# Weight sums of a seven-product stage kept in memory, token work moved from GpSimd to VectorE, and squares summed by matmuls

## The chip, the cores and the metric

One core of a Trainium2 chip runs the program. The metric is device time in microseconds (us). The kernel before was timed three times: 3203.62, 3208.31 and 3211.22 us, median 3208.31. The profile comes from one further execution of it, and every number read from the trace belongs to that execution.

## The reference

The program is one layer of a decoder for a prompt of 2048 tokens and 32 sample tokens (8 sequences of 4), with one set of weights. All 2080 tokens pass through the projections together.

```
h = rmsnorm(x, norm_mix_pre);  z = h @ w_in
m = (sigmoid(gate_a) * (A @ w_branch_a) + sigmoid(gate_b) * (B @ w_branch_b)) @ w_out
x = x + rmsnorm(m, norm_mix_post)
u, g = split(rmsnorm(x, norm_ffn_pre) @ w_ffn_in)          # 1024 -> 2 x 2816
c = conv_b + sum over j of conv_w[j] * up[:, j:j + L]      # up: two earlier rows, then u
f = (gelu(c, tanh) * g) @ w_ffn_out;  x = x + rmsnorm(f, norm_ffn_post)
```

A is a gated linear attention (4 heads, in chunks), B a windowed attention with sinks. `rmsnorm(x, w) = x * rsqrt(mean(x*x) + 1e-6) * w`. All is float32. The change touches the product with `w_ffn_in`, the taps `c`, and the mean of squares for the norm in front of them.

## The kernel before

Tokens stand along the free axis, features along the 128 partitions. The engines run stages one after another: the first norm and projection (0 to 497 us), the two attentions (to about 1045), samples and merge (to about 1360), `project_out_phase` named `mix` (the product with `w_out`, its norm, the residual and the mean of squares for the next norm, to 1639), `ffn_in_phase` (to 2667), and `project_out_phase` named `out` (the product with `w_ffn_out`). Within a stage each engine has its own program, written out by hand; an engine takes its instructions strictly in that order and waits on semaphores. SP issues the DMAs of these stages.

**Split products.** A float32 product is made of three: each operand is cut into a high part (ScalarE copies it into the type fp32r) and a low part (VectorE subtracts the high part from the whole), and TensorE multiplies high by high, high by low and low by high. The class `Pairs` holds this for the FFN input stage: `split_hi` (L442) and `split_lo` (L446) cut weights, `x_high` (L496) and `x_low` (L502) cut tokens.

**Seven products.** The stage takes weights two tiles at a time (one tile of `u`, the tile of `g` that gates it, each 128 columns wide and cut in two halves along the 1024 features: a11, a12, a21, a22), and tokens in two half blocks of 348 or 346 columns. From sums of weight parts and sums of token parts it makes seven products instead of eight, in four banks, and adds them into the four results. A product is 12 matmuls (L519 to L521). Four of the seven weight operands are sums, which GpSimd forms (`sum_weights`, L428, tile `pair_sum`):

```
for i, (x, y, op) in enumerate(((a11, a21, ALU.subtract), (a21, a22, ALU.add), (a22, s[:, 0], ALU.subtract),
                                (a12, s[:, 2], ALU.subtract))):
```

Of the seven token operands four are loaded and scaled by the norm (`scale`, L475) and overwritten with differences (`turn`, L486, GpSimd). GpSimd also makes the low parts of three token operands (`POOL_LOW`), VectorE those of the other four.

**Turns and passes.** There are three passes over the tokens (696, 692, 692 of them), and in each pass 22 turns, one for each pair of tiles: 66 turns. In turn n TensorE makes the products of n, while ScalarE and VectorE cut the weights of turn n + 1 and work up what the products give. VectorE's order within a turn (`body`) is: the three taps of the turn before (L2145, L2147, L2149, result `conv`), split 0, the gate of the turn before (gelu times `g`, L2156), split 1, the sum `u2` (L2167, called `u_ffn` in rows), split 2, the sum `v` (L2175) with the second column half of `g` (L2179), splits 3 and 4, the sum of the second half of `up` (L2188), split 5, the first half of `g` (L2198), split 6. ScalarE copies the first product out (`copy_p1`, L2089, tile `p_ffn`), applies the gelu (L2101), reads the fifth bank (L2096), and makes the high parts between these. TensorE's sixth product waits for `v`, its second for the sum of L2188 of the turn before. GpSimd, besides the weight sums, copies the two columns that the taps reach back to (`head`, L2253, and `keep`, L2242).

The weights of a turn (two tiles, 1 MiB, `pair_raw`, two slots) are loaded by SP two turns ahead; the slot must have been split. The last turn of a pass loads and cuts the first weights again for the next pass; there, too, the tokens of the next pass are cut: one `x_low` behind a split.

**The mix stage.** `project_out_phase` takes five token blocks of 416 columns, each in 8 units of 24 matmuls (L137 to L139). The norm of a block is worked off during the units of the next one; after the last block it stands by itself. For the mean of squares of the new residual ScalarE squares eight tiles in place (`square_x`), GpSimd adds them in three steps (`moments`, L1927, L1929, L1933), and one matmul with ones (`sums_x`, L1967) sums over the partitions into the bank SUMS; ScalarE takes the root, VectorE inverts it (L1880). In the last block VectorE scales the tokens of the first pass in units 2 to 5, and GpSimd makes the four differences behind its last sum of the block.

**The first stage.** GpSimd helps with the norm of the first token blocks (L253) and is then at its end until the attentions, where it sets buffers (L812).

## Time and profile before

| what | value |
|---|---|
| median of three runs | 3208.31 us |
| the profiled execution | 3204.5 us |
| its span in the trace | 3202.7 us |
| TensorE matmul busy (PE) | 2882.5 us, 90% |
| VectorE busy (DVE) | 1916.8 us, 60% |
| ScalarE busy (ACT) | 1163.8 us, 36% |
| GpSimd busy (POOL) | 844.3 us, 26% |

Times are in microseconds from the start of the span, and durations of single operations are in microseconds or, where a view says so, nanoseconds. A row gives the line of the kernel, the engine, the operation, the tile written and the tiles read. A share over the whole span is a mean over stages with different limits; what stands beside an operation in its own stage is read from a timeline of that stretch. In brackets a timeline gives the idle time of the engine ahead of an operation, and what ended it. Matmuls overlap one another, so a matmul's duration holds a tail that the next one covers.

### The profile page before, as it was taken

What the parts mean: (1) busy time and instruction counts of PE and PEld (TensorE: products, weight loads), DVE (VectorE), ACT (ScalarE), POOL (GpSimd) and SP (SyncE); (2) the same over time, 40 slices, a digit from 0 to 9 for tenths busy, and PEclk for the clock granted to TensorE, in tenths of its full rate; (3) what the DMA queues carried; (4) which work ended last, traced back from release to release, by engine and by line L of the source; (5) the groups of instructions that cost most, each with busy time, mean ns of one, the idle gap of its engine ahead of it and who ended that gap; (6) DMA issues with size and microseconds to landing.
All of it is one profiled execution on the core that took longest, in us unless ns stands there. A gap on an engine that the chain in (4) does not pass through costs nothing. (4 is left out here: it accounts for less than half of the span.)

```text
span 3202.7 us, 46842 instructions
## 1 busy us (share of the span) xinstructions
PE 2882.5 (90%) x16214; PEld 2749.9 (86%) x16214; DVE 1916.8 (60%) x2599; ACT 1163.8 (36%) x2078; POOL 844.3 (26%) x763
## 2 busy tenths in 40 slices
PE   4899998999999869989739997999879997999997
PEld 3899997888888769979739996899879997999997
DVE  6200003666666552247679999899989994545453
ACT  4211113444444332245434433334334443443432
POOL 5100001111111102224474446544554440000000
PEclk8999999999999969989869998999989998999999
DMA  4121213333233265445513221322222224543442
GB/s 139 52 74 65 74 68 93 94 88 90 87 92 96 78 214 169 139 162 182 202 43 135 105 96 72 131 90 103 84 75 99 94 92 149 173 161 123 143 147 82
DMA packets 221443, 356.80 MB, mean 111 GB/s; under 512 B 21600, under 2 KB 177824, under 8 KB 221344
## 3 DMA queue, kind: packets, MB, share of 16 engines
q1 hardware_dynamic: 221360, 355.75, 33.0%
q8 instruction: 45, 0.74, 0.1%
q14 instruction: 38, 0.31, 0.0%
HBM read 259.50 MB, written 97.34 MB: 111 GB/s over the span
## 5 line engine op out<-in xcount | busy, mean ns | idle before, releaser
L519 PE MATMUL bank<-x_hi_ffn,pair_hi_ffn 128*128 128x346 f32 (+1 forms) x1848 | 608.9, 329 | 105.6 <-DVE v_ffn L2175 89.4
L520 PE MATMUL bank<-x_hi_ffn,pair_lo_ffn 128*128 128x346 f32 (+1 forms) x1848 | 602.1, 326 | 0.0
L521 PE MATMUL bank<-x_lo_ffn,pair_hi_ffn 128*128 128x346 f32 (+1 forms) x1848 | 601.1, 325 | 0.0
L137 PE MATMUL bank<-h_hi_sb,w_hi_sb 128*128 128x416 f32 x1400 | 512.3, 366 | 16.2 <-POOL h_lo_sb L253 15.3
L139 PE MATMUL bank<-h_lo_sb,w_hi_sb 128*128 128x416 f32 x1400 | 495.1, 354 | 0.0
L138 PE MATMUL bank<-h_hi_sb,w_lo_sb 128*128 128x416 f32 x1400 | 493.1, 352 | 0.0
L519 PEld LDWEIGHTS bank<-x_hi_ffn,pair_hi_ffn 128*128 128x128 f32 x1848 | 356.0, 193 | 124.5 <-DVE v_ffn L2175 57.8
L520 PEld LDWEIGHTS bank<-x_hi_ffn,pair_lo_ffn 128*128 128x128 f32 x1848 | 355.1, 192 | 0.0
L521 PEld LDWEIGHTS bank<-x_lo_ffn,pair_hi_ffn 128*128 128x128 f32 x1848 | 354.7, 192 | 0.0
L137 PE MATMUL bank<-src_hi_out,w_hi_out 128*128 128x416 f32 x880 | 311.0, 353 | 19.1 <-ACT w_hi_out L1770 18.3
L446 DVE TENSOR_TENSOR pair_lo_ffn<-pair_sum_ffn,pair_hi_ffn 128x512 fp32r<-128x512 f32 x264 | 308.3, 1168 | 6.6 <-ACT pair_hi_ffn L442 2.5
L139 PE MATMUL bank<-src_lo_out,w_hi_out 128*128 128x416 f32 x880 | 311.6, 354 | 0.0
L138 PE MATMUL bank<-src_hi_out,w_lo_out 128*128 128x416 f32 x880 | 308.2, 350 | 0.0
L137 PEld LDWEIGHTS bank<-h_hi_sb,w_hi_sb 128*128 128x128 f32 x1400 | 265.5, 190 | 31.3 <-issue 27.7
L138 PEld LDWEIGHTS bank<-h_hi_sb,w_lo_sb 128*128 128x128 f32 x1400 | 265.9, 190 | 10.5 <-issue 7.4
L341 DVE TENSOR_TENSOR w_lo_sb<-w_raw_sb,w_hi_sb 128x1024 fp32r<-128x1024 f32 x43 | 53.6, 1250 | 363.1 <-ACT w_hi_sb L337 363.0
L139 PEld LDWEIGHTS bank<-h_lo_sb,w_hi_sb 128*128 128x128 f32 x1400 | 264.8, 189 | 3.0
L428 POOL TENSOR_TENSOR pair_sum_ffn<-pair_raw 128x512 f32<-128x512 f32 x132 | 196.8, 1492 | 256.7 <-DVE pair_lo_ffn L446 200.1
L442 ACT ACTIVATE pair_hi_ffn<-pair_sum_ffn 128x512 fp32r<-128x512 f32 x264 | 158.1, 624 | 207.7 <-PE bank L521 196.6
L560 ACT ACTIVATE z_stage_sb<-bank 128x416 f32<-128x416 f32 x165 | 84.8, 514 | 378.5 <-PE bank L139 377.9
L446 DVE TENSOR_TENSOR pair_lo_ffn<-pair_raw,pair_hi_ffn 128x512 fp32r<-128x512 f32 x198 | 201.6, 1019 | 6.7 <-ACT pair_hi_ffn L442 6.3
L428 POOL TENSOR_TENSOR pair_sum_ffn<-pair_raw,pair_sum_ffn 128x512 f32<-128x512 f32 x132 | 186.7, 1414 | 40.8 <-DVE pair_lo_ffn L446 39.4
(289 smaller groups left out, 5000.1 us busy)
## 6 DMA issues: line engine op xcount, KB each, us to landing
pair_raw<-w_ffn_in SPq DMA_DIRECT2D x66, 1024.0 KB, 4.9
z<-z_stage_sb SPq DMA_DIRECT2D x175, 208.0 KB, 1.9
w_raw_out<-w_ffn_out SPq DMA_DIRECT2D x60, 512.0 KB, 3.6
src_raw_out<-act SPq DMA_DIRECT2D x55, 416.0 KB, 4.0
w_raw_sb<-w_in SPq DMA_DIRECT2D x35, 512.0 KB, 4.0
gates_mrg<-z SPq DMA_DIRECT2D x80, 208.0 KB, 2.5
w_raw_mix<-w_out SPq DMA_DIRECT2D x25, 512.0 KB, 3.8
x_pre_sb<-xT SPq DMA_DIRECT2D x10, 832.0 KB, 6.1
```

What stands on the lines that cost most here:

```text
L137: pe.matmul(out, w_hi, x_hi, start=first, stop=False)
L138: pe.matmul(out, w_lo, x_hi, start=False, stop=False)
L139: return pe.matmul(out, w_hi, x_lo, start=False, stop=last)
L341: self.nc.vector.tensor_tensor(self.lo[slot][:], self.raw[slot][:], self.hi[slot][:].bitcast(F32), ALU.subtract).then_inc(self.lo_ready.se ...
L428: self.nc.gpsimd.tensor_tensor(s[:, i], x, y, op).then_inc(self.summed.sem, 1)
L442: self.nc.scalar.activation(self.w_hi[:, q], self.weights(slot, q), ACT.Copy).then_inc(self.w_hi_ready.sem, 1)
L446: self.nc.vector.tensor_tensor(self.w_lo[:, q], self.weights(slot, q), self.w_hi[:, q].bitcast(F32), ALU.subtract).then_inc(self.w_lo_read ...
L519: pe.matmul(out, w_hi, x_hi, start=k == 0 and q < 4, stop=False, skip_group_check=True)
L520: pe.matmul(out, w_lo, x_hi, start=False, stop=False, skip_group_check=True)
L521: last = pe.matmul(out, w_hi, x_lo, start=False, stop=k == 3, skip_group_check=True)
L560: nc.scalar.activation(stage[s][:], bank[:, :TB], ACT.Copy).then_inc(psum_read.sem, 1)
```

## The change

1. **Weight sums.** A new function `sum_weights` runs on GpSimd in the first stage, behind its last work on the norm: for each of the 22 pairs of tiles it loads the four parts (1 MiB) by a DMA on GpSimd's own queue into a buffer of the norm, forms the four sums in place, and stores them to a new array `w_ffn_sums` in device memory. The host lays out `w_ffn_in` by parts. In the FFN input stage a load now brings seven operands (three raw parts and four sums, 1.75 MiB, two DMAs), and GpSimd's sums in each turn are gone.
2. **Weights kept over a pass boundary.** The weights of a pass's last turn are those of the next pass's first: the pair of tiles in turn i of pass p is (i - p) modulo 22, and 64 loads take the place of 66. In the last turn of a pass the engines cut tokens only.
3. **Token work.** All seven low parts and the four differences are VectorE's. The scaling is in turns 12 to 15 and the differences in 16 to 19; in the last block of the mix stage the scaling is in units 0 to 3 and the differences in 4 to 7.
4. **Middle tap.** The tap on the row itself with the bias goes from VectorE's tensor_scalar to a ScalarE activation (`tap2`), whose scale and bias GpSimd copies for each turn (`tap`).
5. **Squares.** `moments` is gone. `parts_x` (unit 6 of the next block) sums the eight squared tiles by eight matmuls with 32 columns of ones, each of a group of four to its own 32 rows of SUMS, accumulated twice; ScalarE copies the bank (`copy_parts`), and a matmul with a matrix `mean` of 1/(32 x 1024) (unit 7) completes the sum.
6. **Code form.** A class `Turn` carries the numbers of a turn; more turns are written out ahead of and behind the loop.

On VectorE, the last turn of the first pass of the FFN input stage. `pair_lo_ffn` is the low part of a weight operand, `x_lo_ffn` that of a token operand, `conv_ffn` the taps and gate, `u_ffn` and `v_ffn` the sums. Before:

```order
L2145 TENSOR_SCALAR conv_ffn<-up_ffn,taps_ffn 128x696
L2147 SCALAR_TENSOR_TENSOR conv_ffn<-up_ffn,taps_ffn,conv_ffn 128x696
L2149 SCALAR_TENSOR_TENSOR conv_ffn<-up_ffn,taps_ffn,conv_ffn 128x696
L446 TENSOR_TENSOR pair_lo_ffn<-pair_raw,pair_hi_ffn 128x512
L502 TENSOR_TENSOR x_lo_ffn<-x_raw,x_hi_ffn 128x4x346
L2156 TENSOR_TENSOR conv_ffn<-conv_ffn,g_ffn 128x696
L446 TENSOR_TENSOR pair_lo_ffn<-pair_sum_ffn,pair_hi_ffn 128x512
L502 TENSOR_TENSOR x_lo_ffn<-x_raw,x_hi_ffn 128x4x346
L2167 TENSOR_TENSOR u_ffn<-p_ffn,bank 128x348
L446 TENSOR_TENSOR pair_lo_ffn<-pair_sum_ffn,pair_hi_ffn 128x512
L2175 TENSOR_TENSOR v_ffn<-u_ffn,bank 128x348
```

The same turn after the change, up to the same sum:

```order
L2199 SCALAR_TENSOR_TENSOR conv_ffn<-up_ffn,taps_ffn,conv_ffn 128x696
L2201 SCALAR_TENSOR_TENSOR conv_ffn<-up_ffn,taps_ffn,conv_ffn 128x696
L482 TENSOR_TENSOR x_lo_ffn<-x_raw,x_hi_ffn 128x4x346
L2209 TENSOR_TENSOR conv_ffn<-conv_ffn,g_ffn 128x696
L482 TENSOR_TENSOR x_lo_ffn<-x_raw,x_hi_ffn 128x4x346
L2220 TENSOR_TENSOR u_ffn<-p_ffn,bank 128x348
L482 TENSOR_TENSOR x_lo_ffn<-x_raw,x_hi_ffn 128x4x346
L2228 TENSOR_TENSOR v_ffn<-u_ffn,bank 128x348
```

Ahead of `v` stood three taps, three weight splits and two token low parts; now two taps and three token low parts.

On GpSimd, the first rows of the FFN input stage. `pair_sum_ffn` are the weight sums, `kept_ffn` and `up_ffn` the columns that the taps reach back to. Before:

```order
L428 TENSOR_TENSOR pair_sum_ffn<-pair_raw 128x512 x2
L428 TENSOR_TENSOR pair_sum_ffn<-pair_raw,pair_sum_ffn 128x512 x2
L502 TENSOR_TENSOR x_lo_ffn<-x_raw,x_hi_ffn 128x1392 x3
L2261 MEMSET kept_ffn 128x396
L428 TENSOR_TENSOR pair_sum_ffn<-pair_raw 128x512 x2
L428 TENSOR_TENSOR pair_sum_ffn<-pair_raw,pair_sum_ffn 128x512 x2
L2253 COPY up_ffn<-kept_ffn 128x2
```

After, on the same engine, the first rows of the stage:

```order
L2316 MEMSET kept_ffn 128x396
L2306 COPY up_ffn<-kept_ffn 128x2
L2314 COPY tap_ffn<-taps_ffn 128x2
L2295 COPY kept_ffn<-up_ffn 128x2
L2306 COPY up_ffn<-kept_ffn 128x2
```

What is left in a turn are copies of two columns; one of them, `tap_ffn`, is new.

On GpSimd in the first stage, behind its last work on the norm (L253), where the engine before had nothing up to the next stage. `x_pre_sb` is a buffer of the norm. After:

```order
L253 TENSOR_TENSOR h_lo_sb<-h_pre_sb,h_hi_sb 128x2x416 x2
L521 DMA x_pre_sb<-w_ffn_in 128x2048 x2
L533 TENSOR_TENSOR x_pre_sb<-x_pre_sb 128x512 x4
L535 DMA w_ffn_sums<-x_pre_sb 128x2048
L521 DMA x_pre_sb<-w_ffn_in 128x2048
L533 TENSOR_TENSOR x_pre_sb<-x_pre_sb 128x512 x4
L535 DMA w_ffn_sums<-x_pre_sb 128x2048
```

A load, four sums and a store make one group, and a load waits for the store from the same buffer two groups before.

The diff, cut to its core:

```diff
-            self.nc.gpsimd.tensor_tensor(s[:, i], x, y, op).then_inc(self.summed.sem, 1)
...
+        for to, src in ((slice(0, 3), self.w_src[one(turn.j), :, 0:3]), (slice(3, 7), self.sum_src[one(turn.j)])):
+            sp.dma_start(self.w_raw[turn.w_slot][:, to].rearrange("p q k c -> p q (k c)"), src.rearrange("o p q c -> p (o q) c")
+                         ).then_inc(self.w_in[turn.w_slot].sem, 16)
+    def split_hi(self, act, turn, q):
+        came = self.w_in[turn.w_slot]
+        act.wait_ge(came.sem, came.count((turn.w_pair + 1) * 32))
+        if (due := self.product.count(7 * (turn.n - 1) + (q + 1))) is not None:
             act.wait_ge(self.product.sem, due)
-        self.nc.scalar.activation(self.w_hi[:, q], self.weights(slot, q), ACT.Copy).then_inc(self.w_hi_ready.sem, 1)
+        self.nc.scalar.activation(self.w_hi[:, q], self.w_raw[turn.w_slot][:, self.PART[q]], ACT.Copy).then_inc(self.w_hi_ready.sem, 1)
...
-        self.nc.gpsimd.tensor_tensor(x[out], x[a], x[b], ALU.subtract).then_inc(self.x_turned.sem, 1)
+            dve.wait_ge(self.x_turned.sem, self.x_turned.count(4 * p + (1, 1, 3)[step - 1]))
+        self.nc.vector.tensor_tensor(x[out], x[a], x[b], ALU.subtract).then_inc(self.x_turned.sem, 1)
...
+def sum_weights(pg, pool, buffers):
+    nc, S = pg.nc, pg
+    src, dst = pg.dram["w_ffn_in"], pg.dram["w_ffn_sums"]
+    came, kept = [S["sum_in_even"], S["sum_in_odd"]], [S["sum_stored_even"], S["sum_stored_odd"]]
+    done = S["sum_step"]
+    def load(j):
+        if j >= 2:
+            pool.wait_ge(kept[j % 2].sem, kept[j % 2].count(j // 2 * 16))
+        pool.dma_start(buffers[j % 2], src[j]).then_inc(came[j % 2].sem, 16)
+    load(0)
+    for j in range(KF):
+        if j + 1 < KF:
+            load(j + 1)
+        w = buffers[j % 2]
+        pool.wait_ge(came[j % 2].sem, came[j % 2].count((j // 2 + 1) * 16))
+        for step, (out, a, b, op) in enumerate(((0, 0, 3, ALU.subtract), (3, 3, 2, ALU.add), (2, 2, 0, ALU.subtract),
+                                                (1, 1, 2, ALU.subtract))):
+            if step:
+                pool.wait_ge(done.sem, done.count(4 * j + step))
+            nc.gpsimd.tensor_tensor(w[:, out], w[:, a], w[:, b], op).then_inc(done.sem, 1)
+        pool.wait_ge(done.sem, done.count(4 * j + 4))
+        pool.dma_start(dst[j], w).then_inc(kept[j % 2].sem, 16)
...
+        at = pairs.count * p + i
+        weights = at - p
+        self.slot, self.w_slot = at % 2, weights % 2
+        if t is None:
+            self.i, self.n, self.m, self.pair, self.w_pair = i, at, weights, at // 2, weights // 2
+            self.j = (i - p) % pairs.count
...
+            def copy_parts(b):
+                act.wait_ge(S["x_parts_full"].sem, S["x_parts_full"].count(b + 1))
+                copy(parts[:], SUMS[:, :TB]).then_inc(S["x_parts_copied"].sem, 1)
             def root_x(b):
                 act.wait_ge(S["x_sums_full"].sem, S["x_sums_full"].count(b + 1))
-                nc.scalar.activation(ahead.rstd[:, tokens(b)], SUMS[:, :TB], ACT.Sqrt, bias=eps[:], scale=1.0 / D
-                                     ).then_inc(S["x_rooted"].sem, 1)
+                nc.scalar.activation(ahead.rstd[:, tokens(b)], SUMS[:, :TB], ACT.Sqrt, bias=eps[:]).then_inc(S["x_rooted"].sem, 1)
...
-                    if ahead is not None and tail and 2 <= un < 6:
-                        ahead.scale(dve, 0, un - 2)
+                    if ahead is not None and tail:
+                        (ahead.scale if un < 4 else ahead.turn)(dve, 0, un % 4)
...
-            def moments(b):
-                pool.wait_ge(S["x_squared"].sem, S["x_squared"].count(b + 1))
-                g.tensor_tensor(yn[:, 0:4], yn[:, 0:4], yn[:, 4:8], ALU.add).then_inc(S["moment_added"].sem, 1)
...
+            def parts_x(b):
+                pe.wait_ge(S["x_squared"].sem, S["x_squared"].count(b + 1))
+                pe.wait_ge(S["y_rooted"].sem, S["y_rooted"].count(b + 1))
+                for n in range(NT):
+                    rows = slice(32 * (n % 4), 32 * (n % 4) + 32)
+                    last = nc.tensor.matmul(SUMS[rows, :TB], ones[:, 0:32], yn[:, n], start=n < 4, stop=n >= 4,
+                                            tile_position=(0, 32 * (n % 4)), skip_group_check=True)
+                last.then_inc(S["x_parts_full"].sem, 1)
             def sums_x(b):
-                pe.wait_ge(S["moment_added"].sem, S["moment_added"].count((b + 1) * 3))
-                pe.wait_ge(S["y_rooted"].sem, S["y_rooted"].count(b + 1))
-                nc.tensor.matmul(SUMS[:, :TB], ones[:], moment[:], start=True, stop=True).then_inc(S["x_sums_full"].sem, 1)
+                pe.wait_ge(S["x_parts_copied"].sem, S["x_parts_copied"].count(b + 1))
+                nc.tensor.matmul(SUMS[:, :TB], mean[:], parts[:], start=True, stop=True).then_inc(S["x_sums_full"].sem, 1)
...
-                        if ahead is not None and un == U - 1 and not first(b):
-                            sums_x(b - 1)
+                        if ahead is not None and un >= U - 2 and not first(b):
+                            (parts_x if un == U - 2 else sums_x)(b - 1)
...
+                if turn is not None and not (turn.first and turn.n > 0) and (new := turn.ahead(2)) is not None:
+                    pairs.load(sp, new)
...
+            def tap2(turn):
+                columns = conv_columns(turn.p)
...
+                nc.scalar.activation(conv[turn.slot][:, 0:columns], up[:, 2:2 + columns], ACT.Identity, bias=tap[:, 1:2],
+                                     scale=tap[:, 0:1]).then_inc(S["tap2_done"].sem, 1)
...
-                v.tensor_scalar(out, up[:, 2:2 + columns], tap(2), tap(3), ALU.mult, ALU.add).then_inc(S["tap2_done"].sem, 1)
...
+                    if turn.last and turn.p < LAST_PASS:
+                        pairs.x_high(act, turn.p + 1, q)
+                    elif not turn.last:
...
+                    if turn.known and turn.p < LAST_PASS and SCALE_AT <= turn.i < SCALE_AT + 8:
+                        step = turn.i - SCALE_AT
+                        (pairs.scale if step < 4 else pairs.turn)(dve, turn.p + 1, step % 4)
...
+                nc.gpsimd.tensor_copy(tap[:], taps[:, one(turn.j), 2:4].rearrange("p o c -> p (o c)")).then_inc(S["tap_set"].sem, 1)
...
-                    if isinstance(j, int) and j >= KF - 2 and p < LAST_PASS:
-                        for step in range(2):
-                            pairs.turn(pool, p + 1, 2 * (j - (KF - 2)) + step)
-                    if isinstance(j, int) and j == KF - 1 and p < LAST_PASS:
-                        for q in pairs.POOL_LOW:
-                            pairs.x_low(pool, p + 1, q)
...
+SCRATCH = {"w_ffn_sums": (KF, P, 4, 4 * P), "z": (N_Z, P, T), "o": (8, P, T), "merged": (KD, P, T), "x1": (KD, P, T), "act": (KF, P, T)}
```

## Rows read from the trace of the kernel before

**Rows 1.** The page's busy tenths of 40 slices; PEclk is the granted clock

```profile
PE   4899998999999869989739997999879997999997
...
DVE  6200003666666552247679999899989994545453
...
PEclk8999999999999969989869998999989998999999
```

**Rows 2.** Instructions of L2089: count, ns least/median/most, first and last start

```profile
L2089 ACT ACTIVATE p_ffn<-bank x66: 436/462/465, 1653.9 to 2647.1; 128x346 f32<-128x346 f32 x44, 128x348 f32<-128x348 f32 x22
```

**Rows 3.** Timeline of ScalarE, 1804 to 1833 us: start, duration, then the operation

```profile
1804.35 0.46 ACT L2089 ACTIVATE p_ffn<-bank 128x348 f32<-128x348 f32 x1 [1.28 <-PE bank L521]
...
1817.73 0.46 ACT L2089 ACTIVATE p_ffn<-bank 128x348 f32<-128x348 f32 x1 [1.28 <-PE bank L521]
...
1821.08 0.79 ACT L2101 ACTIVATE conv_ffn<-conv_ffn 128x696 f32<-128x696 f32 x1 [2.36 <-DVE conv_ffn L2149]
...
1831.97 0.46 ACT L2089 ACTIVATE p_ffn<-bank 128x348 f32<-128x348 f32 x1 [1.28 <-PE bank L521]
```

**Rows 4.** Waits of TensorE, 1675 to 2658 us: us in total, times, longest

```profile
PE bank L519 <- DVE v_ffn L2175: 85.6, 52, 12.3
```

**Rows 5.** Timeline of VectorE, 1816 to 1826 us

```profile
1819.02 0.94 DVE L2147 SCALAR_TENSOR_TENSOR conv_ffn<-up_ffn,taps_ffn,conv_ffn 128x696 f32<-128x696 f32 x1
...
1820.96 0.68 DVE L446 TENSOR_TENSOR pair_lo_ffn<-pair_raw,pair_hi_ffn 128x512 fp32r<-128x512 f32 x1
1821.89 0.88 DVE L2156 TENSOR_TENSOR conv_ffn<-conv_ffn,g_ffn 128x696 f32<-128x696 f32 x1 [0.25 <-ACT conv_ffn L2101]
...
1823.72 1.65 DVE L446 TENSOR_TENSOR pair_lo_ffn<-pair_sum_ffn,pair_hi_ffn 128x512 fp32r<-128x512 f32 x1
1825.29 0.50 DVE L2175 TENSOR_TENSOR v_ffn<-u_ffn,bank 128x348 f32<-128x348 f32 x1
```

**Rows 6.** Timeline of GpSimd, the same stretch

```profile
1823.52 1.30 POOL L428 TENSOR_TENSOR pair_sum_ffn<-pair_raw 128x512 f32<-128x512 f32 x1 [1.83 <-DVE pair_lo_ffn L446]
```

**Rows 7.** Timeline of ScalarE around the first pass boundary

```profile
1947.93 0.46 ACT L2089 ACTIVATE p_ffn<-bank 128x348 f32<-128x348 f32 x1 [1.28 <-PE bank L521]
...
2020.19 0.46 ACT L2089 ACTIVATE p_ffn<-bank 128x346 f32<-128x346 f32 x1 [1.22 <-PE bank L521]
```

**Rows 8.** Timeline of VectorE at the same boundary: low parts of a token operand

```profile
1972.69 1.60 DVE L502 TENSOR_TENSOR x_lo_ffn<-x_raw,x_hi_ffn 128x1384 fp32r<-128x1384 f32 x1
...
1981.55 4.50 DVE L502 TENSOR_TENSOR x_lo_ffn<-x_raw,x_hi_ffn 128x1384 fp32r<-128x1384 f32 x1
```

**Rows 9.** Timeline of ScalarE at the start of the FFN input stage

```profile
1678.60 0.46 ACT L2089 ACTIVATE p_ffn<-bank 128x348 f32<-128x348 f32 x1 [1.20 <-PE bank L521]
```

**Rows 10.** Tile `pair_raw`: who reads it (ns least/median/most), and its loads

```profile
L428 POOL TENSOR_TENSOR pair_sum_ffn<-pair_raw x132: 1262/1417/2152, 1639.5 to 2628.8; 128x512 f32<-128x512 f32 x132
...
DMA to landing us min/median/max: 4.7/4.9/12.7
```

**Rows 11.** Timeline of GpSimd, 100 to 503 us

```profile
501.95 0.52 POOL L812 MEMSET k_window_sb<- 128x512 f32 x1 [395.61 <-POOLq L576]
```

**Rows 12.** Timeline of TensorE, 600 to 606 us: full and half width

```profile
603.22 1.09 PE L1111 MATMUL bank<-ident_sb,probs_sb 128*128 128x128 f32 x8 [0.16 <-DVE probs_sb L984]
604.24 1.09 PE L1168 MATMUL bank<-v_tokens_sb,k_end_turned_sb 128*64 128x128 f32 x16
```

**Rows 13.** Timeline of TensorE, 1448 to 1451 us: a float32 matmul, two passes

```profile
1449.34 0.86 PE L1967 MATMUL bank<-moment_mix,ones_mix 128*128 128x416 f32 x2
```

**Rows 14.** Timeline of TensorE in the last block of the mix stage

```profile
1567.48 0.71 PE L137 MATMUL bank<-src_hi_mix,w_hi_mix 128*128 128x416 f32 x1 [9.69 <-DVE w_lo_mix L1853]
```

**Rows 15.** Timeline of VectorE behind the last matmul of the mix stage

```profile
1609.44 9.70 DVE L1869 SCALAR_TENSOR_TENSOR y_normed_mix<-y_mix,norm_w_mix,rstd_mix 128x416 f32<-128x416 f32 x4
...
1621.06 2.33 DVE L1869 SCALAR_TENSOR_TENSOR y_normed_mix<-y_mix,norm_w_mix,rstd_mix 128x416 f32<-128x416 f32 x4
```

**Rows 16.** Timeline of GpSimd in the same stretch

```profile
1627.09 3.68 POOL L1927 TENSOR_TENSOR y_normed_mix<-y_normed_mix 128x1664 f32<-128x1664 f32 x1 [8.95 <-ACT y_normed_mix L1807]
```

More of the change, by code:

```diff
@@ new lines, in sum_weights @@
+def sum_weights(pg, pool, buffers):
[20 more added lines that the diff above has]
+        pool.dma_start(dst[j], w).then_inc(kept[j % 2].sem, 16)
+    for i in range(2):
+        pool.wait_ge(kept[i].sem, kept[i].count(KF // 2 * 16))
@@ L1743, in body @@
                         ahead.load_x(sp, 0)
-                        for n in range(2):
-                            ahead.load(sp, n, n // 2, n % 2, n)
+                        for i in range(2):
+                            ahead.load(sp, Turn(ahead, 0, i))
                     if first(b) and un + 2 < KK:
@@ L1949, in _ @@
             each_last(pool, NB, body)
-            if ahead is not None:
-                for step in range(4):
-                    ahead.turn(pool, 0, step)
-                moments(NB - 1)
         @block.tensor
@@ L2128, in _ @@
-            gelu(LAST_PASS, TOTAL - 1, TOTAL // 2 - 1, 1, KF - 1)
+            turns(act, body)
         @block.vector
```

446 lines of the change are left out of this document (214 added, 232 removed).

## The prediction

> **What bounds the kernel now.** I read the page first, its 40 slices of 80 us: TensorE stands at 9 tenths in most, yet in the FFN input stage (the seven products, slices 21 to 34) it dips to 3 at the start and to 7 at three later places, and VectorE is at 8 and 9 there throughout [rows 1]. A slice cannot say what a change in that one stage is worth, so I measured it in turns. ScalarE copies the first product out once a turn, 66 times; first start to last start is 2647.1 - 1653.9 = 993.2 us for 65 turns, 15.28 us each [rows 2]. The starts themselves show two kinds of turn, 1804.35 to 1817.73 (13.38 us) and 1817.73 to 1831.97 (14.24 us) [rows 3]. The shorter has no wait of TensorE in it: 13.38 us is what 84 matmuls take back to back. So 65 x (15.28 - 13.38) = 123.5 us of the stage is not matmul work. The view of waits says on what: 52 waits on VectorE's `v` sum, 85.6 us, the longest 12.3 us [rows 4].
>
> Why is `v` late? VectorE's own rows have the answer. The same split of 128x512 takes 0.68 us at 1820.96 and 1.65 us at 1823.72, directly ahead of `v` [rows 5], and GpSimd's weight sum of 1.30 us starts at 1823.52 [rows 6]. A VectorE operation that meets a GpSimd one in time is stretched; alone it is not. At a pass boundary it is far worse: three turns take 2020.19 - 1947.93 = 72.3 us instead of 40.1 [rows 7], and the low part of a token block costs 4.50 us where it costs 1.60 us alone [rows 8].
>
> **The change part by part, FFN input stage.** Removed from GpSimd in this stage: four weight sums a turn, 264 in all, and the three low parts and four differences per pass. What stays there is copies of two columns. Moved to VectorE: three low parts and four differences per pass boundary at 1.60 us each. Taken from VectorE: the middle tap (it goes to ScalarE, as one pass over the row like the gelu's 0.79 us [rows 3]).
>
> A turn of VectorE is then 7 splits x 0.68 + 2 taps x 0.94 + a gate of 0.88 + 5 sums x 0.50 = 10.0 us [rows 5], against 13.38 us of TensorE. Does `v` come in time? I count from the start of the copy of product 1. The previous turn's taps can end at 1.6 (the last split of the turn before and the tap on ScalarE are both over before 0; 2 x 0.94 lie between). Then split 0 to 2.3, gelu on ScalarE to 2.45, gate to 3.4, split 1 to 4.1, `u2` to 4.6, split 2 to 5.3. Product 4 ends at 3 x 1.91 = 5.73 (a product is 13.38 / 7 = 1.91 us), so `v` is done at 6.3; TensorE wants it at 4 x 1.91 = 7.64. Slack 1.3 us: the wait goes, and what is late next is TensorE itself.
>
> At a boundary the weights in the last turn of a pass are kept for the first of the next, so seven splits vanish and seven low parts stand in their place. Three of them lie ahead of `v`: 3 x (1.60 - 0.68) = 2.8 us against a slack of 1.3, so 1.5 us late; the two after the sixth product delay the last sum, and so TensorE's second product of the next turn, by another 1 us. I take 2.5 us per boundary, 5 us for both. The eight turns that carry a scaling or a difference put one more operation of this length behind `v`, 1.60 us [rows 8]; that is within the 3.4 us that a turn leaves free.
>
> The first turn takes 1678.60 - 1653.93 = 24.7 us now [rows 2, 9]. VectorE must make all 14 low parts before it reaches `v`: 7 x (0.68 + 1.60) = 16 us, and TensorE sits idle before the sixth product; in that slice its granted clock is 6 tenths of full speed, between its two levels, 2.4 and 1.2 GHz [rows 1]. I leave 2.3 us of its 11.3 us of excess. Gain of the stage: 123.5 - 5 - 2.3 = 116 us.
>
> Cover that could go: each turn now loads 1.75 MiB instead of 1. One MiB lands in 4.9 us at the median [rows 10], so 8.6 us, and it is issued a turn, 13.4 us, before ScalarE wants it. Nothing waits.
>
> **First stage.** GpSimd is idle for 395.6 us up to 501.95 [rows 11], that is from 106.4, and TensorE works through all of it. The 22 weight groups go there. They cannot stretch VectorE, which stands at 0 to 2 tenths in those slices [rows 1]. One group: four sums, each after the other, 4 x 1.42 + handovers = 5.9 us [rows 10]; the load of the next group waits until the store before it has landed. No row shows a transfer issued by GpSimd. The nearest are SP's: lower bound 4.7 us for the store and nothing for its issue, 10.6 us a group, end near 344. Upper bound: each store takes the slowest 12.7 us and an issue another 0.8, 19.4 us a group, end near 538, which puts 41 us on the path. I take the median, 4.9, with 1 us for each of two issues: 12.8 us, end near 393, hidden with 100 us to spare.
> The Trainium skill (DMA: Bandwidth & Descriptors, section SWDGE vs HWDGE vs iDMA) says that GpSimd writes the descriptors of its own transfers into SBUF itself, and the section Bandwidth has 6.15 us for 1 MB issued there; by that figure a group is some 14 us, an estimate, and the end is near 420. No run here shows it, and it would still be hidden.
>
> **The mixer's output stage.** Per token block, eight matmuls of 32 output columns, each group at its own quarter of the bank, replace three GpSimd sums (hidden behind matmuls in the four steady blocks, so nothing is gained there). No row has 32 columns. The nearest: sixteen of half width take 1.09 us where eight of full width take 1.09 us [rows 12], so two column halves run side by side. A full fp32 matmul of 416 columns is 0.86 us with its tail [rows 13]. If four quarters overlap, eight cost two, 1.7 us; if none do, 6.9 us; below nothing is excluded, TensorE issues them in its own stream. I take 1.9, near the half-width row: 4 x 1.9 = 7.6 us.
> The Trainium skill (TensorE: Matmul & The Clock Gate, section Part 3: Packing small matmuls) gives 2.38 times for three column tiles of a 512-wide matmul; by that figure the eight would be 8 x 0.86 / 2.38 = 2.9 us, an estimate, and the sum 4 us higher. The half-width rows here show a factor of two for two tiles.
>
> In the last block TensorE already stands 9.69 us for weights queued behind the prefetch [rows 14]. The prefetch grows by 1.5 MiB, at most 7.4 us at 4.9 us each; the scaling also moves ahead of the unit's split. Against it, GpSimd's sums no longer stretch VectorE there. Bounds 0 and 8; I take 2.
>
> After the last matmul of this stage nothing hides anything. The four norm steps of one half take 9.70 us from 1609.44; GpSimd's differences end at 1618.14 (8.95 us ahead of its next, at 1627.09); the other half, from 1621.06, takes 2.33 us [rows 15, 16]. So 7.4 us go, since the differences are now made in the units before. The three GpSimd sums take 3.68 us and then each half of the one before [rows 16], 6.4 us; in their place come the eight matmuls at no better than half speed (twice 1.7), and the copy takes the place of the handovers: 3 us go. Together -10.4 us, and if the quarters do not overlap, -1.
>
> **The sum.** -116 + 7.6 + 2 - 10.4 = -117 us. The profiled execution took 3204.5 us (span 3202.7 and 1.8 around it), so 3087.5. It lies 3.8 us under the median of 3208.31, the footing on which the new time will stand: 3091.
>
> **Rivals.**
> (a) The wait for `v` stays. The chain of a turn now crosses from ScalarE to VectorE, back and back again, and any missed step of it eats the slack of 1.3 us. For it: `v` is reached in VectorE's strict order behind the gate. Against: the 13.38 us turns exist now with more on VectorE. If the ordinary turns stay at 14.24 us, 58 x 0.86 = 50 us are lost again: 3141; half of them, 3116.
> (b) The weight sums overrun the first stage: upper bound above, 41 us: 3132. For it: no row prices those transfers. Against: it needs every one as slow as the slowest of 66.
> (c) The quarter matmuls run one after another: 4 x 5 + 9 = 29 us: 3120. Against: the half-width row [rows 12].
> (d) Slower than before: the weight loads become the bound. They are issued when the slot's last split is done, so a load that takes longer than a turn stretches the turn to its own length. Before, a turn averages 15.28 us, and the other stages hardly differ in sum; the change loses from the point where a load of 1.75 MiB needs more than 15.3 us, 8.7 us per MiB. At the slowest, 12.7 us per MiB [rows 10], a turn would be 22.2 us and the kernel 3208 + 65 x 6.9 = 3657. Against: the median is 4.9.
>
> **How the numbers follow.** Forecast 3091: 0.66. (a) 0.11, (b) 0.10, (c) 0.08, (d) 0.04, and 0.01 that the new transfers swallow the gain exactly. The forecast's own range is 3077 to 3106: boundaries of 0 to 6 us each, the tail's 0 to 8, a first turn that gains 5 to 11. The range goes up to 3132 so as to take in (b), (c) and half of (a). Faster by over 0.2% (about the least that this kernel's runs can tell from no change, 6 us): 0.94; within it 0.01; slower 0.05.
>
> **What would show it.** Right: starts of the copy of product 1 about 13.4 us apart in all three passes, no wait of TensorE on `v` in ordinary turns, every VectorE split near 0.68 us, GpSimd's last store landed before 450 us, the eight quarter matmuls inside 2 us, and under 30 us between the stage's last matmul and the next stage. Wrong: turns at 14 us with splits at 0.68 (then the chain, not the stretching, was the cause), TensorE's first stage ending after 500 us, or ScalarE waiting on weight loads.

## The result: 3069.47 us, 4.3% faster, and below the forecast range

The changed kernel takes 3069.47 us (median of four runs, 3068.38 to 3073.08) against 3206.44 us before: a ratio of 0.9573, 95% interval 0.9557 to 0.959. The forecast was 3091 us with a range down to 3077. Its sign held, and the wait on `v` went as forecast; the mix stage came out otherwise. The gain was 137 us where 117 were forecast, and the measured time lies 7.5 us under the range.

The profiled execution of the changed kernel took 3068.4 us (span 3066.5). Its page, in the 40 slices that [rows 1] showed of before:

```profile
PE   4899998999999977989977999999999998999997
...
DVE  6300002666666654225667788778877764544453
...
POOL 5555300111111101212220000000011110010100
...
PEclk9999999999999978999997999999999998999999
```

The FFN input stage (slices 22 to 33 here) has lost its three later dips and keeps one of 7 tenths at its start, VectorE fell from 8 and 9 tenths there to 6 to 8, and GpSimd's work now stands in the first five slices. The starts of the copy of product 1, the waits of TensorE in the stage, and all weight splits of VectorE:

```profile
L2134 ACT ACTIVATE p_ffn<-bank x66: 434/462/465, 1641.4 to 2512.6; 128x346 f32<-128x346 f32 x44, 128x348 f32<-128x348 f32 x22
```

```profile
PE bank L495 <- DVE v_ffn L2228: 0.9, 2, 0.5
```

```profile
L428 DVE TENSOR_TENSOR pair_lo_ffn<-pair_raw,pair_hi_ffn x448: 675/686/717, 1629.6 to 2511.4; 128x512 fp32r<-128x512 f32 x150
```

A turn is 871.2 / 65 = 13.40 us, where [rows 2] gave 15.28. The 85.6 us of waits on `v` [rows 4] are 0.9, both counted behind the first turn, and no split is longer than 0.717 us, where 1.65 stood [rows 5]. GpSimd's weight groups in the first stage:

```profile
106.57 1.27 POOL L521 DMA_DIRECT2D x_pre_sb<-w_ffn_in  x2
112.51 6.27 POOL L533 TENSOR_TENSOR x_pre_sb<-x_pre_sb 128x512 f32<-128x512 f32 x4 [4.68 <-DMA x_pre_sb<-w_ffn_in]
119.08 0.58 POOL L535 DMA_DIRECT2D w_ffn_sums<-x_pre_sb  x1 [0.30 <-POOL x_pre_sb L533]
123.59 0.53 POOL L521 DMA_DIRECT2D x_pre_sb<-w_ffn_in  x1 [3.93 <-DMA w_ffn_sums<-x_pre_sb]
...
502.25 0.52 POOL L856 MEMSET k_window_sb<- 128x512 f32 x1 [149.38 <-POOLq L617]
```

Load, sums and store follow each other as forecast, and 149 us are left at the end.

Where the 136 us between the two profiled executions are, by the starts of the same operations in both traces:

| stretch | forecast | measured |
|---|---|---|
| 65 turns, first to last copy of product 1 | -116 | 993.2 to 871.2: -122.0 |
| mix stage, its first matmul to its fourth sum of x | +9.6 | 225.0 to 225.4: +0.4 |
| from there to the last sum of x | -10.4 | 36.8 to 26.1: -10.6 |
| last sum of x to first copy | none | 20.0 to 17.9: -2.0 |
| behind the last turn | none | -1.7 |
| all before the mix stage | none | -0.4 |

The second row scatters: in eight profiles of the changed kernel and of the versions below that leave the quarter matmuls and this stage's loads as they are, the stretch takes 224.5 to 227.2 us.

### The profile page after: what moved, and what is told of

It is laid out like the page before. It is cut to its first block and busy times, and to the rows that moved or that the text cites. A ratio compares the mean times of both kernels' runs of the same rounds, so it can differ in the third digit from the quotient of the medians.

```text
span 3066.5 us, 46307 instructions
## 1 busy us (share of the span) xinstructions
PE 2860.5 (93%) x16294; PEld 2736.0 (89%) x16294; DVE 1666.7 (54%) x2541; ACT 1225.2 (40%) x2135; POOL 512.6 (17%) x661
## 5 line engine op out<-in xcount | busy, mean ns | idle before, releaser
L495 PE MATMUL bank<-x_hi_ffn,pair_hi_ffn 128*128 128x346 f32 (+1 forms) x1848 | 596.0, 322 | 11.2 <-DVE x_lo_ffn L482 7.3
L496 PE MATMUL bank<-x_hi_ffn,pair_lo_ffn 128*128 128x346 f32 (+1 forms) x1848 | 595.7, 322 | 0.0
L424 ACT ACTIVATE pair_hi_ffn<-pair_raw 128x512 fp32r<-128x512 f32 x448 | 280.7, 628 | 272.9 <-PE bank L497 269.8
L428 DVE TENSOR_TENSOR pair_lo_ffn<-pair_raw,pair_hi_ffn 128x512 fp32r<-128x512 f32 x448 | 307.0, 688 | 78.0 <-ACT pair_hi_ffn L424 64.4
L137 PEld LDWEIGHTS bank<-src_hi_out,w_hi_out 128*128 128x128 f32 x880 | 166.0, 189 | 21.0 <-issue 20.1
L138 PEld LDWEIGHTS bank<-src_hi_out,w_lo_out 128*128 128x128 f32 x880 | 166.2, 189 | 3.1 <-issue 0.2
L139 PEld LDWEIGHTS bank<-src_lo_out,w_hi_out 128*128 128x128 f32 x880 | 165.8, 188 | 1.1
```

Of the source, the lines that this page charges most:

```text
L137: pe.matmul(out, w_hi, x_hi, start=first, stop=False)
L138: pe.matmul(out, w_lo, x_hi, start=False, stop=False)
L139: return pe.matmul(out, w_hi, x_lo, start=False, stop=last)
L424: self.nc.scalar.activation(self.w_hi[:, q], self.w_raw[turn.w_slot][:, self.PART[q]], ACT.Copy).then_inc(self.w_hi_ready.sem, 1)
L428: self.nc.vector.tensor_tensor(self.w_lo[:, q], self.w_raw[turn.w_slot][:, self.PART[q]], self.w_hi[:, q].bitcast(F32), ALU.subtract).then ...
L495: pe.matmul(out, w_hi, x_hi, start=k == 0 and q < 4, stop=False, skip_group_check=True)
```

## The experiments

**The wait on `v`: one cause or two?** The forecast put it down to VectorE's splits being stretched by GpSimd. Five runs take this apart. The first adds GpSimd work that nobody waits for:

```diff
+            def idle_sums(turn):
+                for i, q in enumerate((1, 3, 2, 5)):
...
+                    nc.gpsimd.tensor_tensor(idle_out[:], idle_in, idle_in, ALU.subtract).then_inc(S["idle_done"].sem, 1)
```

> The changed kernel, with four subtractions of 128x512 on GpSimd in every turn of the FFN input stage, timed by the same steps of VectorE as the weight sums of before, from data that is not needed into a tile that nobody reads. Theory (VectorE is stretched where a GpSimd operation meets it): ordinary turns go from 13.38 us back to 14.1 to 14.3, the split ahead of the v sum is again 1.65 us where it meets one, TensorE waits on v again by 50 to 85 us in all, the kernel takes about 3069 + 65 x 0.85 = 3125 us. Rival (VectorE simply had too much to do, or the parts waited for GpSimd's sums): nobody waits for these subtractions and VectorE's own work is unchanged, so turns stay at 13.4 and the kernel at 3070.

Measured 3081.74 us (ratio to before 0.9604, 0.9588 to 0.962). Ordinary turns stayed at 13.35 to 13.39 (two took 13.5 and 13.6), although the split ahead of `v` is stretched:

```profile
1802.13 1.04 POOL L2328 TENSOR_TENSOR idle_out_ffn<-x_rstd 128x512 f32<-128x512 f32 x1 [1.44 <-DVE pair_lo_ffn L428]
```

```profile
1802.43 1.28 DVE L428 TENSOR_TENSOR pair_lo_ffn<-pair_raw,pair_hi_ffn 128x512 fp32r<-128x512 f32 x1
```

Of the 12 us more, 10 lie in the first turn (19.1, where the changed kernel has 14.1) and the boundaries; in the profiled execution another 3.6 lie ahead of the mix stage, where the two kernels do not differ. My theory fell in this form: stretching alone does not bring the wait back.

The other side, the kernel before with the weight sums alone taken from memory:

```diff
-            pairs.sum_weights(pool, 0, 0, 0)
...
-                        pairs.sum_weights(pool, n + 1, pair + slot, 1 - slot)
...
+                sum_weights(pg, pool, [x[:].rearrange("p k t -> p (k t)")[:, 0:16 * P].rearrange("p (q c) -> p q c", q=4) for x in norm.x])
```

> The kernel before, with the weight sums alone taken from memory (formed in the first stage, loads of 1.75 MiB); token work on GpSimd, three taps on VectorE, weights cut again at pass boundaries and GpSimd's sums of squares stay as before. GpSimd also makes one copy of two columns a turn that is not used. Theory (stretching): ordinary turns fall to 13.4, TensorE's wait on v falls from 85.6 to under 15 us, and what stays is the pass boundaries and the first turn; about 3206 - 60 to 75 = 3130 to 3146 us. Rival (VectorE's three taps and its own load set the turn): turns stay near 14.2 and the time above 3190.

Measured 3125.11 us (0.9739, 0.9722 to 0.9755), better than expected. Ordinary turns are 13.35 to 13.39 with three taps on VectorE; behind the first turn the wait on `v` is left at the two boundaries only, three turns at each:

```profile
PE bank L503 <- DVE v_ffn L2192: 30.7, 6, 9.4
```

The tap alone goes back to VectorE:

```diff
-            def tap2(turn):
...
+                v.tensor_scalar(out, up[:, 2:2 + columns], by(2), by(3), ALU.mult, ALU.add).then_inc(S["tap2_done"].sem, 1)
```

> The changed kernel with the middle tap back on VectorE. Its 0.63 us lie ahead of v in every turn. Theory (v has 1.3 us of slack): turns stay at 13.38 us, the kernel at 3068 to 3075. Rival (the chain from ScalarE to VectorE and back has no slack): 0.3 to 0.6 us a turn, 20 to 40 us more.

Measured 3071.46 us (0.9575, 0.9559 to 0.9591), turns 13.35 to 13.39: the tap alone costs nothing that can be told. Then both at once, the edits of the first and the third together, with two different operands for GpSimd:

> The changed kernel with both at once: four unread subtractions on GpSimd a turn (two different operands, as the weight sums had) and the middle tap on VectorE. Each alone left the ordinary turns at 13.39 us. Theory (v had 1.3 us of slack after the change; the tap's 0.63 and a split held for 1 us by GpSimd fit in one at a time, not together): turns of 13.7 to 14.3 us, TensorE waits on v in most of them, 3069 + 25 to 55 us. Rival (what made v late before was that the weights' high and low parts waited for the sums themselves, not the shared time): turns stay at 13.4 us, 3070 to 3085.

Measured 3142.58 us (0.9797, 0.9782 to 0.9812). The turns of before are back, 13.8 to 14.3 in most, 14.8 to 15.3 where VectorE also scales or forms differences. TensorE's wait, and the place in GpSimd's and VectorE's timelines:

```profile
PE bank L495 <- DVE v_ffn L2223: 44.9, 61, 2.3
```

```profile
1801.04 1.78 POOL L2321 TENSOR_TENSOR idle_out_ffn<-x_rstd 128x512 f32<-128x512 f32 x1 [0.16 <-POOL idle_out_ffn L2321]
...
1809.72 1.29 POOL L2321 TENSOR_TENSOR idle_out_ffn<-x_rstd 128x512 f32<-128x512 f32 x1 [1.44 <-DVE pair_lo_ffn L428]
```

```profile
1800.97 0.69 DVE L428 TENSOR_TENSOR pair_lo_ffn<-pair_raw,pair_hi_ffn 128x512 fp32r<-128x512 f32 x1
...
1803.50 1.62 DVE L2192 TENSOR_SCALAR conv_ffn<-up_ffn,taps_ffn 128x696 f32<-128x696 f32 x1
...
1809.99 1.57 DVE L428 TENSOR_TENSOR pair_lo_ffn<-pair_raw,pair_hi_ffn 128x512 fp32r<-128x512 f32 x1
1811.49 0.50 DVE L2223 TENSOR_TENSOR v_ffn<-u_ffn,bank 128x348 f32<-128x348 f32 x1
```

Read the pairs. GpSimd starts at 1809.72 and ends at 1811.01; the split that starts at 1809.99 ends at 1811.56, 0.55 us behind GpSimd's end. At 1800.97 the split is first: it takes its 0.69 us, and GpSimd's operation, 1.29 us alone, takes 1.78. So it is no slowing in proportion: whoever starts second is held until the first ends. In all 103 cases of this run in which a split starts during such a subtraction, 0.3 us or more ahead of its end, the split ends 0.54 to 0.55 us behind that end. The Trainium skill (SBUF — State Buffer, section SBUF: two separate sides) describes a port pair that VectorE and GpSimd share as an exclusive lock, held for a whole instruction; these rows agree.

One thing differs from the kernel before: the tap itself is held here in 59 of 66 turns (the 1.62 us above, 0.63 alone), there in 10; there it was mostly the split ahead of the taps that was held.

Since this run also had the longer operation on GpSimd, one more run left the tap on ScalarE:

> The changed kernel with four unread subtractions on GpSimd a turn, now of two different operands (1.3 us each, as in the run with both, where one of the same operand took 1.04), and the middle tap left on ScalarE. It separates the tap from the length of GpSimd's operation. Theory (v's slack of 1.3 us takes one hold of 1 us): turns stay at 13.4 us, 3080 to 3088 us. Rival (it was the longer operation, not the tap, that made the turns 14.0): turns of 13.8 to 14.1, 3110 to 3140.

Measured 3100.53 us (0.9663, 0.9647 to 0.968), above what the theory gave. The turns say why: 13.35 to 13.40 in the ordinary turns of the first two passes and up to 13.5 in the third, but 14.2 to 14.7 in the seven turns ahead of each boundary, where VectorE also scales and forms differences, and 20 in the first turn (19 in the first run). So the theory holds for the turn it was made for: the holds alone fit in the slack, the holds and a tap do not, the holds and a scaling or a difference do not either. The rows give the slack: in the changed kernel `v` ends 6.3 us behind the start of the copy, after VectorE has waited some 0.5 us for product 4; in the kernel before, the turns of 13.39 and 13.41 us with the latest `v` had it at 7.22 and 7.24. So about 1.5 us more of VectorE's time fit ahead of `v`; a hold is 0.9 us (1.57 less 0.69), the tap 0.63 and its handover 0.16.

**Token work back on GpSimd.**

```diff
-        self.nc.vector.tensor_tensor(x[out], x[a], x[b], ALU.subtract).then_inc(self.x_turned.sem, 1)
+        self.nc.gpsimd.tensor_tensor(x[out], x[a], x[b], ALU.subtract).then_inc(self.x_turned.sem, 1)
...
+        ready, ops = (self.x_lo_pool_ready, self.nc.gpsimd) if q in self.POOL_LOW else (self.x_lo_ready, self.nc.vector)
```

> The changed kernel with three low parts per pass and the four token differences back on GpSimd (in the last two turns of a pass and behind the last block of the mix stage). Theory (stretching): the norm steps behind the last block take 9.7 us again beside the differences (7 us more at that end), the first turn and the boundaries grow by 5 to 10 us each: 3069 + 25 to 35 = about 3098. Rival (the boundary is set by how many operations VectorE has, which are fewer here): boundaries get shorter, the kernel stays within 3060 to 3075.

Measured 3109.29 us (0.9689, 0.9673 to 0.9705): 40 us more. The first boundary takes 55.5 us in its three turns (18.96, 17.52, 19.04) and the second 56.6, where the changed kernel takes 41.0, and the norm steps behind the last block are held as before:

```profile
1611.07 9.74 DVE L1927 SCALAR_TENSOR_TENSOR y_normed_mix<-y_mix,norm_w_mix,rstd_mix 128x416 f32<-128x416 f32 x4
...
1622.73 2.33 DVE L1927 SCALAR_TENSOR_TENSOR y_normed_mix<-y_mix,norm_w_mix,rstd_mix 128x416 f32<-128x416 f32 x4
```

**Weights cut again at the boundary.**

```diff
-        weights = at - p
+        weights = at
```

> The changed kernel with the weights of a pass's first turn loaded and cut again at the boundary (66 loads, 64 before). In the last turn of a pass VectorE then has seven splits and seven token low parts, 16 us with its sums and taps on top, against a turn of 13.4 us. Theory (VectorE's own count sets the boundary): the two turns at a boundary grow by 6 to 9 us in all, 12 to 18 us for both: 3069 + 12 to 18. Rival (the splits fill idle time of VectorE, since a turn leaves 3.4 us and the next one as much): 3069 to 3074.

Measured 3078.51 us (0.9597, 0.9582 to 0.9612), 9 us more, less than expected: the two turns of a boundary take 16.63 and 16.09 instead of 14.39 and 13.26.

**The mix stage.** First the sums of squares back on GpSimd:

```diff
-            def parts_x(b):
...
+            def moments(b):
...
+                nc.tensor.matmul(SUMS[:, :TB], ones[:], moment[:], start=True, stop=True).then_inc(S["x_sums_full"].sem, 1)
```

> The changed kernel with the sums of squares back on GpSimd (three additions a block, one matmul). Theory (a quarter-matmul sum costs a steady block about 1 us net, because the block's own time moves by whole microseconds with the granted clock, mean of eight blocks so far 45.1 us against 44.0 with GpSimd's sums; the end of the stage loses the 3.2 us that the matmuls gained): three blocks 1 us shorter each, the last block longer by 0 to 3 us since GpSimd's additions meet VectorE's scaling there, the end 3.2 us longer: 3069 + 0 to 4 us. Rival (the forecast's pricing, 1.9 us in each of four blocks): 7.6 us saved, 3.2 lost, 3065 us.

Measured 3075.07 us (0.9588, 0.9575 to 0.9601), 5.6 us slower, more than the theory or its rival gave. Steady blocks are 44.4 us; the last block is 60.75 (57.70 with the matmuls) and the end 30.7 (26.1), so the end loses 4.5 us and not the 3.2 that I had counted. The last block, first in the kernel before, then here, from one sum to the next:

```profile
1538.07 0.86 PE L1967 MATMUL bank<-moment_mix,ones_mix 128*128 128x416 f32 x2
...
1597.21 0.86 PE L1967 MATMUL bank<-moment_mix,ones_mix 128*128 128x416 f32 x2
```

```profile
1538.77 0.86 PE L2009 MATMUL bank<-moment_mix,ones_mix 128*128 128x416 f32 x2
...
1599.52 0.86 PE L2009 MATMUL bank<-moment_mix,ones_mix 128*128 128x416 f32 x2
```

Then the matmuls twice, and at full width:

```diff
-                for n in range(NT):
+                for n in (*range(NT), *range(NT)):
```

> The changed kernel with the eight quarter matmuls of each block issued twice (the second eight start the sum anew). Theory (each eight cost TensorE 1.53 us at full clock and the block's time then moves with the granted clock): 1.5 us a block on average over the three steady blocks, with single blocks 1 us off either way, and 2.9 us at the end where the granted clock is low; about 3069 + 6 to 10 us. Rival (the eight fill time in which TensorE would otherwise run or wait at the low clock, so they cost almost nothing): 3069 + 3, the end alone.

Measured 3078.32 us (0.9597, 0.9584 to 0.961), 8.8 us more. The sum is what the theory said, its pieces are not: the end takes 27.85 us (26.1 with one set), 1.7 more and not 2.9, and a steady block 47.1 or 47.4, some 2.4 more than the mean of 44.9 with one set of eight, and not 1.5:

```profile
1453.78 0.86 PE L2011 MATMUL bank<-moment_parts_mix,mean_mix 128*128 128x416 f32 x2
...
1500.90 0.86 PE L2011 MATMUL bank<-moment_parts_mix,mean_mix 128*128 128x416 f32 x2
...
1548.32 0.86 PE L2011 MATMUL bank<-moment_parts_mix,mean_mix 128*128 128x416 f32 x2
```

```diff
-                    last = nc.tensor.matmul(SUMS[rows, :TB], ones[:, 0:32], yn[:, n], start=n < 4, stop=n >= 4,
-                                            tile_position=(0, 32 * (n % 4)), skip_group_check=True)
+                    last = nc.tensor.matmul(SUMS[:, :TB], ones[:], yn[:, n], start=n == 0, stop=n == NT - 1)
```

> The changed kernel with the eight squared tiles summed by eight matmuls of full width (128 columns of ones), copy and second matmul as they are. Theory (a float32 matmul of 416 columns takes TensorE 0.37 us from start to next start; the 0.86 us of its row holds a tail that the next one covers): eight take 3.0 us instead of 1.53, at the end 5.9 instead of 3.0; blocks 1.5 us longer on average, 3069 + 6 to 10 us. Rival (0.86 us each, the forecast's unit price): eight take 6.9 us, 3069 + 25.

Measured 3086.59 us (0.9621, 0.9605 to 0.9638), 17 us more: between the two. TensorE's timelines, first the full width, then the changed kernel:

```profile
1445.96 5.75 PE L2004 MATMUL bank<-y_normed_mix,ones_mix 128*128 128x416 f32 x16
```

```profile
1443.52 1.60 PE L2005 MATMUL bank<-y_normed_mix,ones_mix 128*32 128x416 f32 x16
```

Eight full ones take 5.75 us, 0.72 each (not 0.37, my unit here, and not quite the 0.86 of [rows 13], which holds a tail). Eight quarters take 1.60: 3.6 times less, so four column quarters do run nearly side by side.

Last, the changed kernel once more, for the time of a steady block:

> The changed kernel itself, once more and profiled once more. Theory (a steady block of the mix stage with the same instructions takes 43.7 to 46.2 us, by when the granted clock comes back): the periods of its second and third block differ from the 46.1 and 43.8 us of the first profile while their instructions are the same, and the FFN input stage repeats to 1 us. Rival (the difference belongs to the block, by its place in the kernel): 46.1 and 43.8 us again.

Measured 3070.39 us (0.9575, 0.9562 to 0.9588). The second matmul of each block's sum, first in the first profile, then in this one:

```profile
1449.71 0.86 PE L2011 MATMUL bank<-moment_parts_mix,mean_mix 128*128 128x416 f32 x2
...
1495.82 0.86 PE L2011 MATMUL bank<-moment_parts_mix,mean_mix 128*128 128x416 f32 x2
...
1539.59 0.86 PE L2011 MATMUL bank<-moment_parts_mix,mean_mix 128*128 128x416 f32 x2
...
1597.29 0.86 PE L2011 MATMUL bank<-moment_parts_mix,mean_mix 128*128 128x416 f32 x2
```

```profile
1451.98 0.86 PE L2011 MATMUL bank<-moment_parts_mix,mean_mix 128*128 128x416 f32 x2
...
1495.73 0.86 PE L2011 MATMUL bank<-moment_parts_mix,mean_mix 128*128 128x416 f32 x2
...
1541.30 0.86 PE L2011 MATMUL bank<-moment_parts_mix,mean_mix 128*128 128x416 f32 x2
```

46.11 and 43.77 us in the one, 43.75 and 45.57 in the other, from the same program. The windows of two neighbouring blocks in the first profile show what differs (columns: busy us of TensorE, of its weight loads, VectorE, ScalarE, GpSimd with their counts, then the granted clock):

```profile
1434.70:1479.44 44.74, 41.35 (x213) 38.15 (x213) 27.71 (x24) 25.40 (x36) 11.03 (x8) 0.96 0.51 173
1479.44:1525.54 46.10, 42.71 (x212) 39.39 (x212) 27.70 (x24) 25.39 (x36) 11.01 (x8) 0.93 0.49 168
```

Work of VectorE, ScalarE and GpSimd is equal to 0.02 us; the granted clock is 0.96 in one and 0.93 in the other. TensorE's timeline at a block's end has two stops:

```profile
1434.70 0.45 PE L137 MATMUL bank<-src_hi_mix,w_hi_mix 128*128 128x416 f32 x1 [2.06 <-ACT sq_mix L1841]
...
1437.43 0.68 PE L137 MATMUL bank<-src_hi_mix,w_hi_mix 128*128 128x416 f32 x1 [1.33 <-DVE w_lo_mix L1902]
```

Behind them the granted clock stands at the lower of its two levels (1.2, not 2.4 GHz) for some matmuls, which then show 0.55 us instead of 0.35, for about 8 matmuls in the first of the two blocks and about 16 in the second. How much of that a block has differs from one execution to the next.

**A version that beats both.** The first two weight loads of the next stage are issued behind the mix stage's own last weight loads:

```diff
+                    if first(b) and un + 2 < KK:
+                        load_src(0, un + 2)
+                    if tail and un == U - 2 and ahead is not None:
                         for i in range(2):
                             ahead.load(sp, Turn(ahead, 0, i))
-                    if first(b) and un + 2 < KK:
-                        load_src(0, un + 2)
```

> The changed kernel with the first two weight loads of the FFN input stage (3.5 MiB) issued behind the mix stage's own last weight loads instead of ahead of them. Theory (in the last block TensorE waits 5.8 us and then some 5 us in pieces for weights queued behind this prefetch): the last block falls from 57.7 to about 48 to 52 us and the loads still land before the next stage, 3069 - 5 to 9 us. Rival (the token loads, which stay where they are, cause the waits, or the block is set by VectorE's scaling and differences): 3066 to 3071.

Measured 3065.73 us (0.9558, 0.9541 to 0.9574), 3.7 us less, under the 5 to 9 expected. The sums of x in its trace:

```profile
1541.51 0.86 PE L2012 MATMUL bank<-moment_parts_mix,mean_mix 128*128 128x416 f32 x2
...
1593.56 0.86 PE L2012 MATMUL bank<-moment_parts_mix,mean_mix 128*128 128x416 f32 x2
...
1620.32 1.76 PE L2012 MATMUL bank<-moment_parts_mix,mean_mix 128*128 128x416 f32 x2 [0.64 <-ACT moment_parts_mix L1816]
```

The last block takes 52.05 us (57.70 in the changed kernel). Beside the changed kernel on the same chip:

> The version with the first two weight loads issued behind the mix stage's own weight loads, beside the changed kernel on the same chip. If its 52 us of the last block (57.7 in the changed kernel) are the loads and not the clock: the last block is 51 to 54 us again and the median 3 to 6 us under that of the changed kernel. If not: medians within 2 us.

3066.46 us (3064.79 to 3067.51) against 3070.39 (3069.20 to 3070.83), five runs each that do not overlap: 3.9 us, and the last block is 52.3 us again. So the place of the prefetch cost the last block 5.7 us, of which a part comes back in the stretches behind it. TensorE still waits 8.4 us in that block in the first of these two profiles (12.7 in the changed kernel).

## Why the prediction missed its range

**The step that failed: the mix stage, +7.6 and +2 forecast, +0.4 measured.** The price of the eight quarter matmuls was near (1.9 forecast, 1.60 with its tail). Wrong was what stood against it: taking GpSimd's sums away was put at nothing, because matmuls hide them. So 1.9 us went whole onto the path four times. By blocks, the stretch up to the third sum took 1.9 us more where 5.7 were forecast, and the last block 1.4 less where 3.9 more were forecast (57.70 against 59.14).

In the steady blocks, over ten profiles with the quarter matmuls, two blocks take 44.9 us each on average; over the three profiles with GpSimd's sums 44.2, and 44.4 in the one that differs in nothing else. So a block pays 0.5 to 0.7 us. The matmuls are not free: the second set of eight cost 2.4. What comes back shows on TensorE: its waits in a steady block fall from 3.4 us to 2.9 on average, and its matmuls of 0.5 us or more, those at the lower clock, from 17 to 14. With two sets of eight they stand at 3.3 us and 17 again, although VectorE's relief (33.0 to 27.7 us busy in a block) is still there. That speaks for the clock's phase and against VectorE's relief, but it rests on one profile, and the cause stays open.

In the last block GpSimd's sums were not hidden: with them back it is 60.75 us, 3 us above the mean of the eight profiles with the quarter matmuls and the same loads (55.75 to 59.54). The kernel before with only the weight sums changed has a last block of 63.1 us, 4 us more than before in one profile each, so the larger prefetch costs there, as forecast. Taking GpSimd's sums away gives some 3 us of it back. Where the rest comes from these runs do not show: with the differences back on GpSimd the last block is no longer (56.4 us).

The range shared the fault. Its terms (boundaries, the last block, the first turn) reach down from 3091 to about 3082, by 5, 2 and 2 us, and the +7.6 had no lower bound in it.

**The turns, -116 forecast, -122.0 measured.** Ordinary turns came at 13.35 to 13.39, as worked out. Too dear were the rests: 2.5 us for a boundary measured 0.9, and 2.3 us for the first turn measured 0.7. At the boundary I summed durations, 1.60 for a low part and 0.68 for a split; from start to start they are 1.52 and 0.60, and the gelu, for which VectorE waits in an ordinary turn, hides behind the longer low part. So `v` came 0.5 us late and not 1.5. In the first turn VectorE has 11 of its 14 low parts done when the first copy of product 1 starts, and TensorE's one wait in that turn is 2.9 us on `v`, ahead of the sixth product. The turn is only 0.7 us longer than others because that copy is late itself: product 1 ends at 1636.3, and ScalarE, busy with the high parts, copies at 1641.36. So part of the slow start lies ahead of the turn as I measured it.

**What was not in the sum.** The stage's start gained 2.0 us: there is no chain of sums ahead of the first splits, and the kernel before with only the weight sums changed has the same 17.9 us. Behind the last turn 1.7 us went, for which no run gives a cause. And the median lay 1.1 us above the profiled execution, where I had added 3.8.

**What held.** The end of the mix stage (-10.4 forecast, -10.6 measured) held in both its pieces, though the two were not independent (the run with the differences back on GpSimd loses 7.4 us there, the one with the sums back 4.5): the norm steps of the first half take 2.34 us, where [rows 15] had 9.70, and the eight matmuls 3.00 us at the end, where 3.4 were taken:

```profile
1609.53 2.34 DVE L1918 SCALAR_TENSOR_TENSOR y_normed_mix<-y_mix,norm_w_mix,rstd_mix 128x416 f32<-128x416 f32 x4
```

```profile
1619.79 3.00 PE L2005 MATMUL bank<-y_normed_mix,ones_mix 128*32 128x416 f32 x16 [13.73 <-ACT y_normed_mix L1852]
```

The weight groups took 11.1 us each (22 stores issued from 119.1 to 352.3), 12.8 forecast, well hidden. The Trainium skill (DMA: Bandwidth & Descriptors, section Bandwidth) has 6.15 us for 1 MB loaded into SBUF by GpSimd's DMA, and the estimate from it was 14 us a group; here the 22 loads of 1 MiB landed 5.5 us behind their issue at the median and the stores 4.6, so the measurement is lower. Of the rivals, none came. The cause given for the wait on `v` was half of it: the hold by GpSimd was needed for it, and so was the tap on VectorE. The number did not suffer from it, by luck: the change takes both away, and in ordinary turns taking GpSimd's sums away is enough.

## What to carry to other kernels

Price a removed wait by its slack: where two delays together are late and each alone is not, taking away either gives all or nearly all of the gain, and the second edit then buys only margin. Sum an engine's work from start to start, not by durations, which overlap. When work is exchanged, put the removed part at nothing only if a row shows it: here the new matmuls were priced about right, and the sums that they replaced were not free. In a stage with stalls the block's time also moves by when the granted clock comes back, and a single profile of a block can be 1 us off either way.

## What the runs showed of the hardware

VectorE's splits and GpSimd's subtractions hold each other in whole operations, and the one that starts second waits: 1.57 us for a split of 0.69, and 1.78 us for a subtraction of 1.29. A held operation shows as a longer duration, not as idle time. Four column quarters of a float32 matmul overlap almost fully, 1.60 us for eight against 5.75 at full width. The Trainium skill (TensorE: Matmul & The Clock Gate, section Part 3: Packing small matmuls) has 2.38 times for three column tiles; four gave 3.6 times here.
